# Projection of raw bf16 activations with the root applied at eviction, and one attention loop over both chunks

**Profile.** The page is one execution under the profiler, slowest core; times in us unless marked ns, Lnnn a source line. Parts: engine busy times, 40 slices in busy tenths (PEclk is TensorE's granted clock), DMA queues, the critical chain, the costliest instruction groups (busy, mean ns, idle before and its releaser), DMA issues.

```text
span 1890.7 us, 33041 instructions; the slowest of 8 cores (1859.9 to 1890.7 us)
## 1 busy us (share of the span) xinstructions
PE 1669.4 (88%) x10830; PEld 863.3 (46%) x10830; DVE 857.5 (45%) x1278; ACT 644.9 (34%) x1089; POOL 313.1 (17%) x253
## 2 busy tenths in 40 slices
PE   1786778879788872899999999999999999999999
PEld 0332323326555562455555555555444444444444
DVE  1554556566878761553344435335233232232331
ACT  1433433225565571443244335325113122031120
POOL 0432446642534320000000001001000000000000
PEclk9998988778999995999999999999999999999999
DMA  9434896773669628367567466446665566566553
GB/s 188 143 106 101 140 162 128 140 217 63 182 124 195 122 80 258 128 186 218 151 215 221 140 227 192 151 123 195 190 219 177 173 217 184 178 201 189 177 154 115
DMA packets 174002, 315.10 MB, mean 167 GB/s; under 512 B 35328, under 2 KB 79488, under 8 KB 170704
## 3 DMA queue, kind: packets, MB, share of 16 engines
q1 hardware_dynamic: 170416, 289.39, 50.8%
q0 software_dynamic: 2256, 23.25, 9.5%
q10 hardware_dynamic: 1168, 0.36, 0.1%
HBM read 291.04 MB, written 64.01 MB: 188 GB/s over the span
## 4 chain that ended last, share of the span: by engine, by line
PE 75%; DVE 7%; DMA 6%; issue 4%; SPq 3%; ACT 3%; POOL 1%; DVEq 0%; ACTq 0%; POOLq 0%
PE ps L812 23%; PE ps L821 23%; PE ps L716 9%; PE ps L797 6%; PE ps L758 5%; PE ps L782 3%; DVE arena L935 2%; DMA arena<-fd 2%; DMA poolw<-pool_w 1%; DVE arena L1024 1%; ACT arena L888 1%; PE ps L788 1%; DMA arena<-xT 1%; PE ps L701 1%; PE ps L786 1%
## 5 line engine op out<-in xcount | busy, mean ns | idle before, releaser
L821 PE MATMUL ps<-arena 128*128 128x512 bf16 x2048 | 457.9, 379 | 0.0
L812 PE MATMUL ps<-arena 128*128 128x512 bf16 x2048 | 452.0, 380 | 0.0
L716 PE MATMUL ps<-arena 128*128 128x512 bf16 x1312 | 343.1, 414 | 36.5 <-DVE arena L935 19.9
L821 PEld LDWEIGHTS ps<-arena 128*128 128x128 bf16 x2048 | 200.0, 98 | 235.5
L812 PEld LDWEIGHTS ps<-arena 128*128 128x128 bf16 x2048 | 199.9, 98 | 232.8 <-issue 2.5
L1024 DVE TENSOR_TENSOR arena<-arena 128x512 bf16<-128x512 bf16 x384 | 210.5, 569 | 188.0 <-ACT arena L888 176.9
L1050 DVE TENSOR_TENSOR arena<-arena 128x512 bf16<-128x512 f32 x256 | 177.8, 695 | 254.1 <-ACT arena L919 253.6
L919 ACT ACTIVATE arena<-ps 128x512 f32<-128x512 f32 x256 | 152.9, 597 | 344.6 <-PE ps L812 342.9
L888 ACT ACTIVATE arena<-ps 128x512 bf16<-128x512 f32 x384 | 208.0, 594 | 159.0 <-PE ps L758 154.7
L716 PEld LDWEIGHTS ps<-arena 128*128 128x128 bf16 x1312 | 134.8, 105 | 214.5 <-issue 124.3
L758 PE MATMUL ps<-arena 128*128 128x128 bf16 x1536 | 157.3, 247 | 27.2 <-ACT arena L888 14.0
(11 more groups left out here) (68 smaller groups left out, 1060.7 us busy)
## 6 DMA issues: line engine op xcount, KB each, us to landing
arena<-wup_bf SPq DMA_DIRECT2D x256, 256.0 KB, 3.3
arena<-wdn_bf SPq DMA_DIRECT2D x256, 256.0 KB, 2.9
arena<-xT SPq DMA_DIRECT2D x48, 512.0 KB, 5.7
arena<-wo_bf SPq DMA_DIRECT2D x64, 256.0 KB, 3.6
arena<-xT SPq DMA_DIRECT2D x8, 2048.0 KB, 9.0
out<-arena SPq DMA_DIRECT2D x64, 256.0 KB, 2.1
arena<-vsc SPq DMA_DIRECT2D x72, 192.0 KB, 5.5
arena<-vsc SPq DMA_DIRECT2D x16, 768.0 KB, 9.5
```

Of the source, the lines that this page charges most:

```text
L716: t = e.matmul(bank(k["bank"]), lhsT=lhsT, rhs=rhs, start=kt == 0, stop=kt == 7)
L812: t = e.matmul(bank(k["bank"]), lhsT=wring[k["wt"] % NW][:, j, :], rhs=cT[:, j, :], start=j == 0, stop=j == 7)
L821: t = e.matmul(bank(k["bank"]), lhsT=wring[k["wt"] % NW][:, j, :], rhs=ffT[:, 8 * q + j, :], start=q + j == 0, stop=q == 3 and j == 7)
```

**Timings so far.**

| | before |
|---|---|
| time, median of 3 (us) | 1883.06 (1882.19 to 1883.76) |
| profiled execution: its time, span of the slowest core (us) | 1892.24, 1890.7 |
| TensorE busy | 1669.4 us, 88% |
| VectorE, ScalarE, GpSimd busy | 857.5, 644.9, 313.1 us |
| projection matmuls L716 | 1312, 343.1 us busy |
| MLP matmuls L821 | 2048, 457.9 us busy |
| chain that ended last, by engine | PE 75%, DVE 7%, DMA 6%, issue 4% |

**Task.**

```python
a = rms_norm(x, mix_norm_g)                       # x: (4, 8192, 1024) float32
proj = einsum('bsd,de->bse', a, w_in)             # [u | q | k | v], 512 columns each
y_pool = multiscale_pool_mixer(u, pool_w, pool_scale)   # trailing means of 2/4/8/16 minus the token,
                                                  # a 128x128 map per group, a scale per channel
# 8 heads of 64, q and k RMS-normed per head, T5 bias, three patterns (window, dilation)
# (128,1), (512,4), (2048,16), combined by their softmax denominators
y_attn = dilated_attention_mixer(q, k, v, q_norm_g, k_norm_g, rel_bias)
h = x + concat(y_pool, y_attn) @ w_out
y = h + relu(rms_norm(h, mlp_norm_g) @ w_up)**2 @ w_down          # w_up: (1024, 4096)
```

**Modification.**

- x is loaded by GpSimd's queue with conversion to bf16, three blocks deep, and is itself the operand of the projection. mix_norm_g is multiplied into the weights once (step WF, weights loaded in float32 through a staging buffer, k and v in quarters). 1/rms is multiplied in when a result leaves PSUM; for v, whose tokens lie on the partitions, a column of it is made with a diagonal product and a reduction (XT).
- In block 0 the four k groups run together, one slice of the channels after the other, as x and weights arrive (GJ). In block 3 u is computed for 16 columns only.
- The projection uses all 8 banks of PSUM; ScalarE squares q and k from SBUF after the eviction (ZQ), VectorE ends q, GpSimd ends k, and ScalarE scales the pooled result.
- The bias table is read backwards by ScalarE from SBUF, without the flipping matmul, and has six load buffers.
- Attention is one loop of 384 units. Projection filling is spread from unit 0 to 180, in blocks 10 and 11 q, k and v come first and u last; from unit 172 the loads of chunk 2 may be issued; at 192 come the JOIN, the first weights and the residual, at 194 the mix, and the MLP filling runs from 198 to 386.
- Conversions of the MLP weights to bf16 in DRAM: 2 of 18 under the projection instead of 8, the others under units 6 to 222.

```diff
-def x_load(P, b, s):
-    P.bump("x_ld%d" % s, 16)
-    P.add("XL", b=b, s=s)
+def x_load(P, b):
+    if b:
+        P.bump("x_ld%d" % (b % 3), 32)
+    P.add("XL", b=b, free_mm=P.n.get("mm_end%d" % (b - 3), 0))
 
 
 def x_square(P, b, s, eng):
@@ -119,39 +119,47 @@
 def x_sum(P, b, sq):
     bank, use = P.bank()
     P.bump("x_on")
-    P.bump("x_rs", 2)
-    P.add("XO", b=b, bank=bank, use=use, sq=sq)
-
-
-def x_norm(P, b, kt):
-    P.bump("x_norm")
-    P.add("XN", b=b, kt=kt, free_mm=P.n.get("mm_end%d" % (b - 2), 0))
+    P.bump("x_rs")
+    P.add("XO", b=b, bank=bank, use=use, sq=sq, free=P.ev_end.get(b - 2))
+
+
+def x_column(P, b):
+    P.bump("x_dg")
+    P.bump("x_rt")
+    P.add("XT", b=b)
+
+
+def w_load(P, what):
+    P.add("WL", what=what, mm=P.total.get("mm", 0))
+
+
+def w_fold(P, what, kts):
+    for kt in kts:
+        P.add("WF", what=what, kt=kt, n=P.bump("ws_" + what))
...
 OWN_ORDER = "u0 q0 u1 u2 q1 u3 v0 q2 v1 q3 v2 k0 v3 k1 k2 k3".split()
-HALO_ORDER = "v0 k0 v1 k1 v2 k2 v3 k3".split()
+HALO_ORDER = "k0 v0 k1 v1 k2 v2 k3 v3".split()
+LAST_ORDER = "q0 k0 v0 q1 k1 v1 q2 k2 v2 q3 k3 v3 u0 u1 u2 u3".split()
+FIRST_ORDER = "k0 k1 k2 k3 v0 v1 v2 v3".split()
 
 
 def block_thunks(P, pend, b, sq_next):
 
-    order = OWN_ORDER if b >= 4 else (["u0", "u1", "u2", "u3"] if b == 3 else []) + HALO_ORDER
+    order = LAST_ORDER if b >= 10 else OWN_ORDER if b >= 4 else (["u0", "u1", "u2", "u3"] if b == 3 else []) + (HALO_ORDER if b else FIRST_ORDER)
     n = len(order)
     at = {}
 
     def put(frac, f):
         at.setdefault(min(n - 1, int(n * frac)), []).append(f)
 
+    if b + 2 < NBLK and b:
+        put(0, lambda: x_load(P, b + 2))
+    if b == 0:
+        put(0.4, lambda: w_fold(P, "v", range(8)))
+    if b in (1, 2):
+        what = "uq"[b - 1]
+        put(0, lambda: w_load(P, what))
+        for s in range(4):
+            put(0.55 + 0.12 * s, lambda s=s: w_fold(P, what, (2 * s, 2 * s + 1)))
     if b + 1 < NBLK:
         for s in range(4):
-            put(0.02 + 0.07 * s, lambda s=s: x_square(P, b + 1, s, sq_next))
-        put(0.45, lambda: x_sum(P, b + 1, sq_next))
-        for kt in range(8):
-            put(0.55 + 0.055 * kt, lambda kt=kt: x_norm(P, b + 1, kt))
-            if kt % 2 and b + 2 < NBLK:
-                put(0.55 + 0.055 * kt, lambda kt=kt: x_load(P, b + 2, kt // 2))
+            put(0.25 + 0.1 * s, lambda s=s: x_square(P, b + 1, s, sq_next))
+        put(0.75, lambda: x_sum(P, b + 1, sq_next))
+        put(0.9, lambda: x_column(P, b + 1))
...
 def make_plan():
     P = Plan()
     pend = []
-    for s in range(4):
-        x_load(P, 0, s)
+    x_load(P, 0)
+    x_load(P, 1)
+    x_load(P, 2)
     for s in range(4):
         x_square(P, 0, s, "act")
+        w_fold(P, "k", (2 * s, 2 * s + 1))
+    P.add("GJ")
+    P.banks = [4, 5, 6, 7, 0, 1, 2, 3]
     x_sum(P, 0, "act")
-    for kt in range(8):
-        x_norm(P, 0, kt)
-        if kt % 2:
-            x_load(P, 1, kt // 2)
+    x_column(P, 0)
     for b in range(4):
-        for t in block_thunks(P, pend, b, "act"):
+        for i, t in enumerate(block_thunks(P, pend, b, "act")):
             t()
-    tab = table_thunks(P)
+            if b == 3 and i == 8:
+                table_first(P)
+    tab = [lambda pw=pw: table_load(P, pw) for pw in range(6)]
+    tab += [lambda pw=pw, hg=hg: table_exp(P, pw, hg) for pw in range(6) for hg in range(2)]
     for b in range(4, 8):
         for i, t in enumerate(block_thunks(P, pend, b, "act" if b < 7 else "pool")):
             t()
-            if tab and i % 2 == 1:
+            if tab and i % 3 == 1:
                 tab.pop(0)()
-            if i in (4, 12):
+            if i == 12 and b in (5, 7):
                 convert(P)
     for t in tab:
         t()
@@ -503,15 +511,25 @@
         loads.remove(ld)
         emit_load(P, ld[1], ld[2])
     P.banks = [b for b in P.banks if b < 2]
-    fill = [t for b in range(8, 12) for t in block_thunks(P, pend, b, "pool")]
-    fill += [lambda: tick(pend) for _ in range(12)]
-    attention(P, 1, loads, fill, 16, 0, len(fill), tuple(range(10, 150, 14)))
-    load_mix(P, 0)
-    load_resid(P, 0)
-    fill = [lambda it=it: mlp_item(P, it) for it in ITEMS]
-    attention(P, 2, loads, fill[:ITEMS.index(("u", 3, 20, 0))], 0, 10, ITEMS.index(("u", 3, 20, 0)), ())
+    def kv_end():
+        P.n["kv_end"] = 1
+
+    def joined():
+        P.join(PROJ_SEMS)
+        first_weights(P)
+        load_resid(P, 0)
+
+    proj = [t for b in range(8, 12) for t in block_thunks(P, pend, b, "pool")]
+    for t in proj[:16]:
+        t()
+    items = [lambda it=it: mlp_item(P, it) for it in ITEMS]
+    cut = ITEMS.index(("u", 3, 20, 0))
+    fill = spread(proj[16:], 0, 180)
+    fill += [(172, kv_end), (192, joined), (194, lambda: load_mix(P, 0))] + spread(items[:cut], 198, 386)
+    fill.sort(key=lambda x: x[0])
+    attention(P, pend, loads, fill, tuple(range(6, 150, 18)) + tuple(range(152, 232, 10)))
...
     winv = A.take(32768).rearrange("p (u k e) -> p u k e", u=4, k=8)
-    xst = [A.take(4096, F32) for _ in range(4)]
-    xsq = [A.take(2048) for _ in range(4)]
-    rstd = A.take(2048, F32)
-    aT = [A.take(8192).rearrange("p (k t) -> p k t", k=8) for _ in range(2)]
-    raw = [A.take(2048, F32) for _ in range(3)]
-    sq = [A.take(1024) for _ in range(2)]
+    aT = [A.take(8192).rearrange("p (k t) -> p k t", k=8) for _ in range(3)]
+    xsq = A.take(8192).rearrange("p (k t) -> p k t", k=8)
+    rstd = [A.take(2048, F32) for _ in range(2)]
+    raw = [A.take(2048, F32) for _ in range(4)]
+    sq = [A.take(1024) for _ in range(3)]
     rsqk = [A.take(2048, F32) for _ in range(2)]
-    zs = [A.take(1024) for _ in range(3)]
+    zs = [A.take(1024) for _ in range(5)]
+    diag = A.take(2048, F32).rearrange("p (e t) -> p e t", e=4)
+    identf = A.take(512, F32)
...
+            elif kind == "GJ":
+                for kt in range(8):
+                    ew.wait_ge(S["xp%d" % (kt // 2)], 16)
+                    ew.wait_ge(S["ws_k"], kt + 1)
+                    for e4 in range(4):
+                        t = e.matmul(bank(e4), lhsT=winv[:, 2, kt, 128 * e4:128 * e4 + 128], rhs=aT[0][:, kt, :],
+                                     start=kt == 0, stop=kt == 7)
+                        if kt == 7:
+                            t.then_inc(S["mm"], 1)
...
+                        if b < 4 and what == "u":
+                            o, rhs = o[:, 0:16].rearrange("p (r c) -> p r c", r=4), r4(rhs)[:, :, 124:128]
...
-            elif kind == "TM":
-                pw = k["pw"]
-                ew.wait_ge(S["hk_ld%d" % (pw % 2)], 16 * (pw // 2 + 1))
-                if k["use"]:
-                    ew.wait_ge(S["mb%d" % k["bank"]], k["use"])
-                e.matmul(bank(k["bank"]).rearrange("p (h q) -> p h q", h=4), lhsT=jxF,
-                         rhs=hk[pw % 2][:, k["hg"] * 4:k["hg"] * 4 + 4, :], start=True, stop=True).then_inc(S["t_mm"], 1)
...
+            elif kind == "ZQ":
+                z = k["z"]
+                ew.wait_ge(S["mb%d" % k["bank"]], k["use"] + 1)
+                if z >= 3:
+                    ew.wait_ge(S["k_bones"], z - 2)
+                e.activation(out=sq[z % 3], in_=raw[z % 4], func=AF.Square).then_inc(S["z_sq"], 1)
...
+            elif kind == "UM":
+                i = k["i"]
+                ew.wait_ge(S["u_mm"], i + 1)
+                if i >= 2:
+                    ew.wait_ge(S["ust%d" % (i % 2)], 16 * (i // 2))
+                e.activation(out=us[i % 2], in_=bank(k["bank"]), func=AF.Copy, scale=pscale[:, k["g"]:k["g"] + 1]).then_inc(S["mb%d" % k["bank"]], 1)
...
+                src = hk[pw][:, hg * 4:hg * 4 + 4, :]
                 if p == 0:
                     dst = dst.rearrange("p h (r a) -> p h r a", r=4)
-                    src = src.rearrange("p h (a r) -> p h r a", r=4)
-                e.activation(out=dst, in_=src, func=AF.Exp).then_inc(S["mb%d" % b], 1)
-                ew.wait_ge(S["mb%d" % b], k["use"] + 1)
-                e.activation(out=rsx, in_=eps_t, func=AF.Copy).then_inc(S["t_exp"], 1)
+                    src = bass.AP(src.tensor, src.offset + 127, [list(src.ap[0]), [128, 4], [-1, 4], [-4, 32]])
+                else:
+                    src = bass.AP(src.tensor, src.offset + 127, [list(src.ap[0]), [128, 4], [-1, 128]])
+                e.activation(out=dst, in_=src, func=AF.Exp).then_inc(S["t_exp"], 1)
...
-            if kind == "XN":
-                b, kt = k["b"], k["kt"]
-                ew.wait_ge(S["x_rs"], 2 * (b + 1))
-                if k["free_mm"]:
-                    ew.wait_ge(S["mm"], k["free_mm"])
-                e.scalar_tensor_tensor(out=aT[b % 2][:, kt, :], in0=xst[kt // 2][:, (kt % 2) * 512:(kt % 2) * 512 + 512],
-                                       scalar=gmx[:, kt:kt + 1], in1=rstd, op0=ALU.mult, op1=ALU.mult).then_inc(S["x_norm"], 1)
+            if kind == "WF":
+                what, kt = k["what"], k["kt"]
+                if what in "kv":
```

(175 more changed lines are left out.)

161 lines of the change are left out of this document (62 added, 99 removed).

**Estimate beforehand.** Behind 756 us TensorE is busy almost without a gap; the part ahead is not bound by TensorE's work. Start 20, projection 98, first chunk's attention 10 and seam 22 sum to 150 us: predicted 1735 us, range 1685 to 1795.

**After the run.** Run time went up by 1.7%.

| | before | after |
|---|---|---|
| time, median (us) | 1882.2 | 1912.7 |
| ratio, 95% interval | | 1.0168 [1.0154, 1.0181] |
| profiled execution: its time, span (us) | 1892.2, 1890.7 | 1911.4, 1909.8 |
| TensorE, VectorE busy | 1669.4, 857.5 us | 1652.1, 775.0 us |
| ScalarE, GpSimd busy | 644.9, 313.1 us | 691.0, 219.5 us |

Three of the four compute engines do less work and the kernel takes 1.7% longer. In some executions the cores of one die or of both run at a lower granted clock and take some per cent longer; the ratios here leave such executions out, and stages are read from cores that were not slowed. The windows of the profile after stand in the order of the earlier trace rows (busy us and count of PE, PEld, DVE, ACT, POOL; granted clock; DMA share; GB/s). The stretches are cut where the stages now lie: start, the rest of the blocks that run alone, the units of chunk 1, the seam.

What follows compares the result with a forecast made beforehand.

Steps and rivals of the forecast that it cites:

- attention of chunk 1: 10 us less, since VectorE loses work: First chunk's attention: VectorE loses about 35 us and gets 17, ScalarE gets 14; 10 us gain taken.
- seam: 22 us less: Between the chunks: of 24.5 and 10.5 us of waiting, 22 us taken back, second chunk's keys, queries and values coming earlier.
- start and projection: 118 us less: Ahead of the first chunk's attention: 20 us from earlier first products, 98 us from a projection of about 280 instead of 378.
- the 20 us taken for the start: Kernel start: first products wait for a quarter of x and one weight slab; four groups done by about 26 us.
- the sum: Projection: TensorE's work 231 us at full clock, 248 at 0.93, with 30 idle about 280 instead of 378: 98 us less.
- what is saved or lost ahead of it reaches the end at full size: Behind 756 us TensorE is busy almost without a gap and unchanged, so savings ahead reach the end in full.
- The strongest way named to a slower time: x's converting queue, stores and weights make transfers the bound, seam stays, ScalarE slows attention; about 1890 us; chance of slower 0.04.

**Why the prediction was wrong.**

**The main cause of the outcome is one shared list of delayed steps.** In one attention loop with the projection's list passed in, each head-sum matmul (the sum of squares over a head, for the norm of q and k) follows directly on its own projection group, and each pooling map on its operand; TensorE stands still for the eviction and the square between them, in 17 of 23 cases for 1.84 or 1.85 us, 49.3 us in sum, and 29.0 us more for the pooling. Put back on a list of their own, with all else of the change kept, these steps made the kernel 66 us faster (ratio to the kernel before 0.9815 instead of 1.0168); put into the kernel before as the only edit, the shared list made that one 52 us slower (1940.4 beside 1888.1 us). Without it the change would have been a gain of 1.8%. The second cause, the conversions at the seam (below), is smaller, but taken away alone it too would have turned the loss into a gain, of 0.7%. The prediction did not see the list: it went through engines and bytes and took the order of the steps as given, though `pend` as a new argument, and the local `pend = []` that went, stood in the diff and in the function.

**The step "attention of chunk 1: 10 us less, since VectorE loses work" failed.** The prediction set what VectorE loses against what VectorE and ScalarE get. The stretch from the first scores to the seam got 57 us longer (62 by the medians of the cores), though it no longer holds some 13 us of waits for the second chunk's loads. VectorE did get 27 us less work (218 us in 280 before, 191 in 368 after), more than the 18 taken, but was not what ended last; ScalarE got 27 us more and not 14. Even with the list put right the stretch takes 309 us beside 311, so the 10 us were not there either: the scores' wait for ScalarE's exponential is then 34.2 us in total, beside 10.8 before the change. ScalarE has the squares of k and the pooled scaling as new work in between; that these are the reason was not isolated.

**The step "seam: 22 us less" had the wrong sign.** The prediction took 22 us back of 35: 24.5 us of stillstand before the first MLP matmul and 10.5 us of waiting for the second chunk's queries. The 10.5 us went, but the stillstand grew from 24.5 to 63.7 us. The prediction counted the kernel's own 6.5 MB and left out the conversions of w_down, which the change moved from units 38 to 136 to units 152 to 222. GpSimd had nothing to wait for at the seam: it issued one at 704.1 us and the last three at 711.4 to 713.0 us. While they ran, a 256 KB weight load of w_out needed a median of 39.4 us to land, and SyncE, which issues the loads, was held: the first 14 weights took it 43 us. The mix, issued behind them, the residual and the loads of q, k and v, came last. With the conversions at units 6 to 126 these loads took 5.3 us, the 14 issues 7.5 us, the stillstand was 28.5 us, and the kernel took 45 us less. Even so 28.5 of the 35 us are left: 6.5 of the forecast 22 were there. The Trainium skill, page "DMA: Bandwidth & Descriptors", section "Issuing engines are not separate DMA queues", says that transfers from different issuing engines run on the same 16 DMA engines and interleave. By that rule a conversion issued by GpSimd slows a load issued by SyncE, and the trace agrees, 39.4 beside 5.3 us.

The two gains overlap: the own list and the early conversions together gave a ratio of 0.978, only 73 us less than the changed kernel. The seam kept its gain, and a load of v that took 31.4 us, while conversions ran, cost TensorE 20.1 us in the units. A transfer moved out of one gap has to go somewhere.

**The step "start and projection: 118 us less" was right in kind and too large.** It is 78 us on the slowest cores, 74 by the medians of the cores. Of the 20 us taken for the start about 11 came: the first four groups were done by 27 us, as forecast, but TensorE then waited again, and the 70 matmuls that it had done by 47 us the kernel before had done by 58 us. The projection missed the idle time and the clock: the sum allowed 30 us of idle time at a clock of 0.93; measured were 54 us in 295 at 0.90. In three context blocks v was the last group, so the first v eviction of the next block, with one k group between (once the narrow u groups too), had to wait for the store from the same, single buffer: VectorE stood 33.3 us for it, with the k evictions behind. The kernel before had one group between too and no such wait: its store landed in a median of 7.1 us, during which VectorE had the normalising pass to do, while the changed kernel's three took 11.3 to 14.4 us. With all k groups first and all v groups behind them the first scores came 23 us earlier still, and with that the stage gained 97 us of the 118.

**What held.** Behind the first MLP matmul nothing changed (1135.4 and 1136.1 us), so what is saved or lost ahead of it reaches the end at full size. The normalising pass and the flipping matmuls are gone, and with them TensorE's waits of 19.9 and 18.0 us for them ahead of the attention; what each is worth in time was not measured alone. The strongest way named to a slower time, the transfers as the bound and more work on ScalarE, was half right for the seam (they were the bound there, but through the conversions in DRAM and not through x) and missed the main cause; its 1890 us were also short of the 1912.7.

**What to carry to other kernels.**

Where a planner fixes the order of the work, read what moves the delayed steps on, and for each producer and consumer what stands between them after the change; a merged loop or a shared list can pull them together without one instruction being changed. Check this in the trace by a wait of the same length at most instances (here 1.84 or 1.85 us in 17 of 23). Place large background transfers where no demanded load is near, and look where an engine without waits will issue them at once; a single buffer whose store is its reader needs some groups between the last write of one block and the first of the next.

**What the runs showed of the hardware.**

The clock made the waits dearer than their length. The stretch with the shared list ran at a granted clock of 0.87 and with the list put right at 0.93. The same 2839 matmuls kept TensorE busy for 265.6 us and for 248.8 us, so of the 59 us that this stretch lost 42 are idle time and 17 the higher clock. In the same way the 1089 and 1088 matmuls ahead of the first scores took 260.2 us at a clock of 0.90 with k and v in turn, and 248.1 us at 0.96 with all v groups last (slowest cores). At the stillstand the clock is 0.53, a little over the lower level of 1.2 GHz.

A burst of converting transfers held the queue of the engine that issues plain loads: 14 issues took 43 us beside it and 7.5 us without it, while the transfer of 1 MB issued after it took 12.2 and 12.4 us.
